# Experts' entry and exit reordered, norms given rooms of their own, 24 modulation columns moved, and three unread products added

## The edit

It has five parts.

- Router: the logits of the first 128 tokens are formed ahead of the second half's sums; the first gather waits for the selection (pick) alone and the weights are waited for afterwards; three products of 512 columns, whose results nothing reads, follow the last small products of the router.
- Columns: 24 of layer b0's 48 modulation columns are loaded and multiplied in the first pair of the experts instead of in layer a1; GpSimd issues the loads once the first expert block has landed.
- Scatter: both experts of a pair are summed in PSUM, so that four banks instead of eight are added into x; in the last pair the tokens go half by half, and the first half's squares for the norm behind are formed within the loop.
- y of the narrow expert is copied out by ScalarE and VectorE, a half each; the route's update stands ahead of the last scatter.
- Small norms: mk and kn work in a room of their own (the unused gates), mk's sums and mq's rotation stand inside the first product of mv, kn's sums one unit later, and one attention starts one slot later.

```diff
-EARLY_MODS = 48
+EARLY_MODS = 24
+ROUND_MODS = (48 - EARLY_MODS) // 2
...
-            slots[33] += [items for n in sorted(mid) for items in mid[n]]
+            slots[33] += [ph("logits")] + [items for n in sorted(mid) for items in mid[n]]
...
-        n_mk = small_norm(B + "mk", "mk", 4, f"{pre}_bk_g", 1.0 / 64, 2, ("tmp", 0, 1024), mat="blk64",
-                          need=landed(mk) + [("n_scaled", B + "mq")], sum_after=[("n_scaled", B + "mq")],
-                          y_after=[("n_done", B + "mq")], post=("rope", "64"), turn=0,
+        n_mk = small_norm(B + "mk", "mk", 4, f"{pre}_bk_g", 1.0 / 64, 2, ("g1", 0, 1024), mat="blk64",
+                          need=landed(mk), sum_after=[("n_read", B + "mq")], post=("rope", "64"), turn=0,
...
-        n_kn = small_norm(B + "kn", "kn", 4, f"{pre}_kn_g", 1.0 / 64, 0, ("tmp", 0, 1024), mat="blk64",
-                          need=landed(kn) + [("n_done", B + "qn")], sum_after=[("n_done", B + "qn")])
+        n_kn = small_norm(B + "kn", "kn", 4, f"{pre}_kn_g", 1.0 / 64, 0, ("g1", 0, 1024), mat="blk64",
+                          need=landed(kn) + [("n_done", B + "mk")], sum_after=[("n_read", B + "qn")])
...
-        slots[10] += [ph("n_sq", nm=n_mk), ph("n_turn", nm=n_mq), ph("n_rope", nm=n_mq)]
-        slots[11] += [ph("n_sum", nm=n_mk), ph("n_fin", nm=n_mk)]
+        slots[10] += [ph("n_sq", nm=n_mk), ph("n_rope", nm=n_mq), ph("n_fin", nm=n_mk)]
+        mv[0]["mid"] = {4: [ph("n_sum", nm=n_mk), ph("n_turn", nm=n_mq)]}
...
-        slots[18] += [ph("n_sum", nm=n_kn), ph("n_fin", nm=n_kn)]
+        slots[19] += [ph("n_sum", nm=n_kn), ph("n_fin", nm=n_kn)]
...
-        m_at = (13, 15, 17, 19, 20, 21, 22, 23, 24, 25)
+        m_at = (14, 16, 18, 20, 21, 22, 23, 24, 25, 26)
...
+                for n in range(3):                                   # TensorE, router
+                    mm(psum[:, n, :], con("ident"), R["h"].rearrange("p k t -> p (k t)")[:, 0:512], start=True, stop=True)
...
+                if q == 0:                                           # TensorE, gather, ahead of the weights
+                    need(("first_weigh",))
...
             def scatter(r, q):
+                rows = 96 if q else P
                 pe.wait_ge(vector_round, r.at("r_back", q))
-                for n in range(2):
...
+                pe.wait_ge(scalar_round, r.at("r_half", q, 0))
+
+                def both(o, c, tokens):
+                    mm(o, y_e[0][0:rows, c * P:(c + 1) * P], back[0][0:rows, tokens], start=True, stop=False)
+                    return mm(o, y_e[1][:, c * P:(c + 1) * P], back[1][:, tokens], start=False, stop=True)
+
+                for u in range(4):
+                    b = bank_at[q, "back", u]
+                    o = bank_of(r, b)
+                    if q < PAIRS - 1:
+                        tiles = [(o[:, j * T:(j + 1) * T], 2 * u + j, slice(0, T)) for j in range(2)]
+                        side = u // 2
+                    else:
+                        side = u % 2
+                        tiles = [(o[:, f * P:(f + 1) * P], 4 * side + f, slice(u // 2 * P, (u // 2 + 1) * P)) for f in range(4)]
+                    if side:
+                        pe.wait_ge(vector_round, r.at("r_half", q, 1))
+                    for tile in tiles:
+                        last = both(*tile)
...
-                need(("h_tok", 1, 1), ("first_weigh",))
+                need(("h_tok", 1, 1), ("first_pick",))
...
-                for half in range(2):                                # ScalarE, pair
-                    A(y_e[1][:, half * 512:(half + 1) * 512], sbank(2 + 2 * half), ACT.Copy).then_inc(
-                        scalar_round, r.step(("r_half", q, half)))
+                A(y_e[1][:, 0:512], sbank(2), ACT.Copy).then_inc(scalar_round, r.step(("r_half", q, 0)))
+                if q == PAIRS - 1:
+                    act.wait_ge(vector_round, r.at("r_added", 0))
+                    A(x_room(dict(room="m", half=0))[0], R["x"][:, :, 0:P], ACT.Square).then_inc(
+                        scalar_round, r.step())
...
+                    if q == 0 and 3 <= at < 3 + 2 * ROUND_MODS:      # VectorE, pair, behind each step
+                        ada_column(at - 3)
...
+                pool.wait_ge(round_loaded[0], 16)                    # GpSimd
+                with pool.Fori(0, n_passes) as p:
+                    with pool.Fori(0, 2) as e:
+                        seen = (p * 2 + e) * ROUND_MODS
+                        for j in range(ROUND_MODS):
+                            if j >= MODS:
+                                pool.wait_ge(mods_used, seen + (j - MODS + 1))
+                            pool.dma_start(mod_in[:, j % MODS, :], arrays["mods"][2, e * ROUND_MODS + (EARLY_MODS + j)]).then_inc(
+                                round_mod_loaded[j % MODS], 16)
+                        pool.wait_ge(mods_used, seen + ROUND_MODS)
```

More of the change, by code:

```diff
@@ L128 @@
 PHASES = ("n_sq", "n_sum", "n_fin", "n_turn", "n_rope", "h_prep", "h_span", "h_mul", "h_mm", "h_post", "h_out",
-          "a_load", "a_soft", "a_weigh", "a_turn", "a_out", "a_copy", "lam_in", "lam_sum", "lam_out", "c_sub",
+          "a_load", "a_soft", "a_weigh", "a_turn", "a_out", "a_copy", "lam_in", "lam_sum", "lam_out", "c_sub", "logits",
           "rope_tables", "tables", "consts", "mod_cols", "acol", "x_sq", "x_sum", "x_fin", "x_mul", "x_aff")
@@ L442, in make_plan @@
             plan.append(dict(kind="experts"))
-            plan.extend(whole_norm("b0m", 2, "b0_mix_g", 0, "b", []))
+            plan.extend(whole_norm("b0m", 2, "b0_mix_g", 0, "m", []))
             mid = None
@@ L483, in make_plan @@
         n_qn = small_norm(B + "qn", "qn", 4, f"{pre}_qn_g", 1.0 / 64, 0, ("tmp", 0, 1024), mat="blk64",
-                          need=landed(uq[:2]) + [("n_done", B + "mk")], sum_after=[("n_done", B + "mk")])
-        n_kn = small_norm(B + "kn", "kn", 4, f"{pre}_kn_g", 1.0 / 64, 0, ("tmp", 0, 1024), mat="blk64",
-                          need=landed(kn) + [("n_done", B + "qn")], sum_after=[("n_done", B + "qn")])
+                          need=landed(uq[:2]) + [("n_done", B + "mq")], sum_after=[("n_done", B + "mk")])
+        n_kn = small_norm(B + "kn", "kn", 4, f"{pre}_kn_g", 1.0 / 64, 0, ("g1", 0, 1024), mat="blk64",
+                          need=landed(kn) + [("n_done", B + "mk")], sum_after=[("n_read", B + "qn")])
         n_qp = small_norm(B + "qp", "qp", 2, f"{pre}_qr_g", 1.0 / 32, 0, ("soft", 1536, 2048), mat="blk32",
-                          need=landed(uq[2:]), sum_after=[("n_done", B + "kn")], post=("rope", "32"), turn=1)
+                          need=landed(uq[2:]), sum_after=[("n_read", B + "kn")], post=("rope", "32"), turn=1)
         n_ca = small_norm(B + "ca", "ca", 4, f"{pre}_ln_g", 1.0 / 512, 2, ("tmp", 0, 1024), total=True,
@@ L539, in make_plan @@
         taps = [ph("tap", layer=l, tap=i, need=[("conv_gate_used", u["g"]) for u in cg]) for i in range(CONV_W)]
-        for i, n in ((6, 3), (7, 3), (8, 3), (9, 1), (10, 1), (11, 1), (12, 1), (20, 2), (21, 2), (22, 2), (23, 2),
+        for i, n in ((6, 3), (7, 3), (8, 3), (9, 2), (11, 1), (12, 1), (20, 2), (21, 2), (22, 2), (23, 2),
                      (24, 2), (25, 2), (26, 2), (27, 2), (28, 2)):
@@ L651, in bank_numbers @@
             put(q, "down_w", part)
-        for kind in "wn":
-            for u in range(4):
-                put(q, "back_" + kind, u)
+        for u in range(4):
+            put(q, "back", u)
     return at
@@ L711, in build @@
             off += nt * T
+        gates_at = 18 * T
         R["g0"], R["g1"], R["g2"] = R["gates"][:, 0:8, :], R["gates"][:, 8:16, :], R["gates"][:, 16:24, :]
@@ L742, in build @@
         hid_flat = work[:, off:off + D_FE]
+        hid_at = off
         off += D_FE + D_FE // 2
@@ L766, in x_room @@
         def x_room(it):
-            base, half = hb if it["room"] == "a" else temp2, it["half"]
+            base, half = {"a": hb, "b": temp2, "m": hid_at}[it["room"]], it["half"]
             sq = work[:, base:base + 2048].rearrange("p (a t) -> p a t", t=T)[:, :, half * P:(half + 1) * P]
@@ L782, in room @@
                 return {"hb": hb, "tmp": tmp1, "soft": tmp1 + 2048}[name]
-            return {"tmp": temp2, "soft": temp2 + 2560}[name]
+            return {"tmp": temp2, "soft": temp2 + 2560, "g1": gates_at + 8 * T}[name]
         def soft(ln):
@@ L836, in build @@
         book.restart()
-        ring_open = sem("ring_open")
+        ring_open, mods_used = sem("ring_open"), sem("mods_used")
+        round_mod_loaded = [sem(f"round_mod{i}_loaded") for i in range(MODS)]
         tensor_round, scalar_round, vector_round = sem("tensor_round"), sem("scalar_round"), sem("vector_round")
@@ L993, in unit @@
                     for k in range(kt):
+                        for item in it.get("mid", {}).get(k, ()):
+                            (n_sum if item["kind"] == "n_sum" else n_turn)(item["nm"])
```

(61 more changed lines are left out.)

## What the kernel has to compute

```python
# first block, layer l (moe in layer 1)
ada = silu(c) @ ada_w[l] + ada_b[l]
x = x + g1 * token_mixer(rmsnorm(x, norm_mix_g[l]) * (1 + sc1) + sh1, ...)
h = rmsnorm(x, norm_ffn_g[l]) * (1 + sc2) + sh2
x = x + g2 * (swiglu(h, ...) if l == 0 else moe_swiglu(h, ...))

def moe_swiglu(t, router, w1, w3, w2):
    vals, idx = lax.top_k(t @ router, 2)
    wts = softmax(vals)
    comb = sum(one_hot(idx, 8) * wts[..., None], axis=1)
    for e in range(8):
        out = out + comb[:, e:e+1] * swiglu(t, w1[e], w3[e], w2[e])

# second block, layer l
mod = silu(c_2) @ w_mod_2[l] + b_mod_2[l]        # 48 columns of 128
x = x + g1 * token_mixer_2(rms_norm(x, g) * (1 + sc1) + sh1, ...)
x = x + g2 * channel_mixer(rms_norm(x, g) * (1 + sc2) + sh2, ...)

def token_mixer_2(h, ...):                       # its small norms
    q_a = rms_norm(q_lat, g) @ w_uq              # ql, then qn and qp
    kv  = rms_norm(kv_lat, g) @ w_ukv            # kl, then kn and va
    q_nope, q_pe = rms_norm(q_a[..., :64], g), rope(rms_norm(q_a[..., 64:], g))
    k_nope = rms_norm(kv[..., :64], g)
    q_b = apply_rope(rms_norm(qkv[0], g))        # mq
    k_b = apply_rope(rms_norm(qkv[1], g))        # mk
    ...
```

## Where the time went without the edit

| what | value |
|---|---|
| time, median of 3 runs | 2811.8 us (2810.11 to 2812.09) |
| profiled execution | 2808.96 us, span 2806.8 us |
| PE busy | 2740.6 us (98%) |
| DVE, ACT busy | 944.4 us, 532.4 us |
| loads of all weights | 706.66 MB, mean 252 GB/s |
| a column's load and VectorE product | 512 KB; 1279 ns |
| layer a1's mixer, 560 to 764 us | PE busy 191.91 of 204.00 us, DVE 145.57 us |
| router, 764 to 797 us | PE busy 25.47 of 33.00 us, granted clock 0.72 |
| first gather, from 796.97 us | 10.10 us; the later ones 7.34 us |
| first load of expert weights issued | 796.40 us |
| waits of PE in b1's norms | 1.43, 1.47, 1.21, 4.56 us |

### Profiler output for the unedited kernel

One profiled execution on the slowest core, in us unless ns is written; L12 is line 12 of the kernel. 1 busy time (PEld: TensorE's weight loads), 2 busy tenths in 40 slices (PEclk: granted clock), 3 DMA queues, 4 the chain that ended last, 5 costly groups with the idle time before them and its releaser, 6 DMA issues.

```text
span 2806.8 us, 45811 instructions
## 1 busy us (share of the span) xinstructions
PE 2740.6 (98%) x19537; PEld 2139.6 (76%) x19537; DVE 944.4 (34%) x2191; ACT 532.4 (19%) x1116; POOL 94.1 (3%) x181
## 2 busy tenths in 40 slices
PE   7999999999889999999999999899999998999999
PEld 6789988978788745555555548688988996889888
DVE  2654332487520000001001004564355235633330
ACT  3332100323120001101101103333122023231210
POOL 0000110011100000000000000000011000000000
PEclk9999999999989999999999999999999999999999
DMA  9536665566669988999999975233376543334432
GB/s 383 192 123 230 262 258 214 224 245 234 205 268 427 387 357 352 427 426 394 426 426 390 425 339 212 105 121 112 137 276 243 208 167 109 117 120 157 166 113 98
DMA packets 70330, 706.66 MB, mean 252 GB/s; under 512 B 7793, under 2 KB 8049, under 8 KB 31601
## 3 DMA queue, kind: packets, MB, share of 16 engines
q1 hardware_dynamic: 44640, 610.92, 54.4%
q0 software_dynamic: 25488, 92.81, 9.3%
HBM read 702.65 MB, written 1.05 MB: 251 GB/s over the span
## 4 chain that ended last, share of the span: by engine, by line
PE 66%; DMA 2%; DVE 2%; ACT 1%; issue 0%; DVEq 0%; ACTq 0%; SPq 0%
PE psum L970 29%; PE psum L1214 8%; PE psum L1226 7%; PE psum L985 4%; PE psum L1197 4%; PE psum L1264 3%; PE psum L1290 2%; DMA work<-in_m 2%; PE psum L1258 2%; PE psum L1171 1%; PE psum L1235 1%; PE psum L1034 1%; PE psum L1307 1%; PE psum L1120 1%; PE psum L994 1%; PE psum L1084 1%
## 5 line engine op out<-in xcount | busy, mean ns | idle before, releaser
L970 PE MATMUL psum<-hT,ring 128*128 128x256 f32 x4544 | 995.0, 380 | 3.2 <-DVE hT L1807 1.6
L970 PEld LDWEIGHTS psum<-hT,ring 128*128 128x128 f32 x4544 | 859.7, 190 | 126.0 <-ACT work L1548 2.7
L970 PE MATMUL psum<-work,ring 128*128 128x256 f32 x1624 | 356.4, 381 | 8.9 <-DVE hT L1803 8.2
L970 PEld LDWEIGHTS psum<-work,ring 128*128 128x128 f32 x1624 | 308.8, 191 | 53.8 <-DVE hT L1803 9.5
L1214 PE MATMUL psum<-ring,work 128*32 128x256 f32 x2880 | 186.5, 380 | 0.0
L2338 POOL DMA_DIRECT2D mod_in<-in_mods x176 | 93.4, 531 | 2536.1 <-DVE ada L2217 2491.2
L2217 DVE CUSTOM_DVE_ANT_0 mod_in<-mod_in,c_rows,cols 128x1024 f32<-128x1024 f32 x128 | 160.0, 1279 | 53.5 <-DMA mod_in<-in_mods 46.3
L2183 DVE TENSOR_TENSOR work<-work,psum 128x128 f32<-128x128 f32 x119 | 34.3, 288 | 414.3 <-ACT work L1587 414.3
L985 PE MATMUL psum<-hT,ring 128*128 128x128 f32 x1408 | 163.6, 278 | 3.1 <-DMA ring<-in_w_in 2.2
L985 PEld LDWEIGHTS psum<-hT,ring 128*128 128x128 f32 x1408 | 161.8, 194 | 3.8 <-DMA ring<-in_w_in 2.3
L1226 PE MATMUL psum<-ring,work 128*64 128x256 f32 x1280 | 147.0, 382 | 0.0
(11 more groups left out here) (248 smaller groups left out, 2517.1 us busy)
## 6 DMA issues: line engine op xcount, KB each, us to landing
ring<-in_m SPq DMA_DIRECT2D x112, 2048.0 KB, 16.2
work<-in_m SPq DMA_DIRECT2D x56, 2048.0 KB, 17.2
ring<-in_w_in SPq DMA_DIRECT2D x46, 2048.0 KB, 8.3
mod_in<-in_mods POOLq DMA_DIRECT2D x176, 512.0 KB, 5.3
ring<-in_up SPq DMA_DIRECT2D x22, 2048.0 KB, 7.8
ring<-in_f SPq DMA_DIRECT2D x11, 2048.0 KB, 8.9
ring<-in_down SPq DMA_DIRECT2D x16, 1408.0 KB, 6.9
ring<-in_w_o SPq DMA_DIRECT2D x8, 2048.0 KB, 8.5
```

The costliest lines, as they stand in the source:

```text
L970: last = mm(gbank(it["bank"])[:, j, :], wt[:, k, col0 + j * P:col0 + (j + 1) * P], rhs[:, k0 + k, :], start=(n == 0), stop=(n == total - 1))
```

## Measured

| | before | after |
|---|---|---|
| median of 20 runs | 2808.78 us | 2804.15 us |
| range of the runs | 2806.78 to 2813.82 us | 2802.13 to 2808.73 us |
| profiled execution | 2808.96 us, span 2806.8 us | 2803.82 us, span 2802.0 us |
| PE busy | 2740.6 us | 2741.5 us |

What follows compares the result with a forecast made beforehand. TensorE was taken to bound the kernel nearly everywhere. The sum was 2811.8 - 17 (norms) - 3 (exit) - 2 (router) - 3 (layer a1) + 11 (columns) = 2798 us, range 2785 to 2812.

Steps and rivals of the forecast that it cites:

- The columns among the experts: First pair of experts: 30 us of added column transfer, of which some 11 us come out as TensorE waits for expert weights.
- Layer a1: Layer a1's mixer: losing 24 VectorE products gives perhaps 3 us of its 12 idle ones.
- The small norms: Norms of b0 and b1: reasons of all four TensorE waits go, four fifths counted, 17 us for both layers.
- The exit and the router: Behind the experts, fewer additions into x and earlier squares save 3 us; in the router, earlier logits and gather save 2 us.
- the unread products: Router, ahead of the first gather: the products whose results nothing reads fall into a wait and are free.
- The way to a slower kernel: Later expert pairs make up none of the 30 us, gains stay 25: 2817 us; slower by over 0.2% given chance 0.11.

## Afterwards

### Why the prediction was right in its range and wrong in its sum

The kernel got 4.6 us faster by the medians (ratio 0.9985, 0.9979 to 0.9991), because 24 columns of 0.5 MB were moved from a layer where they delayed TensorE by about 16 us to a pair of experts where they delay it by 22 us, while the other parts gained about 11 us together. The prediction had foreseen 14 us: the time, 2804.15 us, lies in its range, but the likeliest outcome was put at a gain of over 0.2%, and it was 0.15%, an outcome that had been given a chance of 0.12. That the time came so near was in part luck: layer a1 gave 13 us more than its estimate, while the columns cost 11 us more and the small norms gave 12 us less, and the kernel before took 3 us less in twenty runs than in the three that the sum starts from.

**The columns among the experts: the step that failed.** It was argued that of the columns' 30 us of transfer all but 11 us would fall into unused time of the queues, most of it in the pair behind, and that these 11 us would come as waits for expert weights. Measured were 21.9 us: the first pair took 251.6 instead of 229.7 us, and 229.8 us with the columns back in their old layer. The amount of transfer was right. The cost of the bytes was put a little low, and a second cost was left out: what VectorE holds up while it waits for the columns.

What made TensorE wait is shown in two parts. With the loads alone, neither awaited nor used by VectorE, the pair took 244.4 us: 14.7 us by the bytes, nearly all as waits for expert weights, whose blocks landed in 28.9 us instead of 13.6. About half of the transfer did stay hidden in that run, which moved 426 instead of 406 GB/s in the first pair and 408 instead of 388 in the second. The Trainium skill, "DMA: Bandwidth & Descriptors", "Queues, rings and completion order", says that each DMA engine alternates between the queues that have work, a packet at a time. The trace agrees with that: around the up products of the first pair the weights' queue had 83.5% of the engines' time beside the columns' queue, against 99.1% before.

The other 7.2 us, by difference, come with VectorE, which waits about 4.6 us for each late column ahead of products that TensorE needs. With the full change TensorE stood 10.6 us for VectorE and 6.4 us for weights in that pair, and ran slower behind the two longest waits. That VectorE is busy for only 37 of 154 us there is of no help, since its order is fixed. With an eighth of the bytes and every wait and product kept, the pair took 229.8 us and the kernel 2782.5 us, so the products themselves cost nothing that shows.

**Layer a1: mis-sized.** The loss of 24 VectorE products was put at 3 us of 12 idle ones. It gave about 16: TensorE's waits of 12.0 us for the gated products went to 0.2 us, and with them a lower clock behind the longest. Before, VectorE waited there for a column's load and then made the product (L1803) that TensorE waited for:

```profile
711.84 1.28 DVE L2217 CUSTOM_DVE_ANT_0 mod_in<-mod_in,work,cols 128x1024 f32<-128x1024 f32 x1 [5.13 <-DMA mod_in<-in_mods]
...
713.05 0.69 DVE L1803 TENSOR_TENSOR hT<-psum,work 128x512 f32<-128x512 f32 x1
```

```profile
713.79 8.86 PE L970 MATMUL psum<-work,ring 128*128 128x256 f32 x32 [5.11 <-DVE hT L1803]
```

These 32 product instructions took 8.86 us at a granted clock of 0.81, against 7.07 us elsewhere. With all columns back the waits were 11.3 us again. VectorE stood at columns there, partly for their loads and partly for their products; no run tells the two apart in this layer. In both places VectorE's fixed order puts a column, with its wait, ahead of a product that TensorE needs.

**The small norms: mis-sized by a new wait.** All four waits of each layer were expected to go, for a gain of 17 us in both layers. They did go, but the second block gained 4.9 us, because the attention's steps were moved one slot later in the same edit. Its second softmax then stands on VectorE behind the norm of qn, and TensorE waits 4.62 us for it in each layer and runs slowly behind it, at a granted clock of 0.57 in the first of them. With the steps in their earlier slots the second block took 5.9 us less; waits of 1.21 and 2.35 us in each layer and of 0.8 us in one came instead, 7.9 us in both layers. So even the better order leaves part of the waits, and the norms and the attention share VectorE's one order.

**The exit and the router: about right.** 3 us were expected behind the experts: from the last scatter to the second block's first product 14.5 us passed instead of 18.7, as the sums for the norm start earlier and run at a granted clock of 1.00 instead of 0.57; the pairs ahead of it took 1.0 us more. In the router 2 us were expected and 2.9 us came. That the unread products fall into a wait and are free was almost right: they end as the gather begins, hold it back by 0.95 us, and pay for that with a gather of 7.56 us instead of 9.99 us. Of the 1.5 us that this leaves, 0.67 us reach the first up product, which then waits 0.66 us for its weights; that is below what the runs resolve.

**The way to a slower kernel** that was named, that all 30 us of transfer come out as waits, did not happen: 21.9 us came out, and a third of them in a way that it did not name. By itself the move of the columns did make the kernel slower, by 0.18% (0.08% to 0.27%).

### What to carry to other kernels

Idle share of a queue in a later stretch is not full room for work put into an earlier one: 30 us of added transfer cost 14.7 us of waits here, with 17 us of unused share in the pair behind. Ask in which stretch the wait will fall, and whether the engine that waits has slack there. Work that is not urgent, put between urgent instructions of an in-order engine, costs the wait for its own data and not only its 1.28 us. That was so where the columns were put (7.2 of 21.9 us), and the traces show the same order of things where they were taken from (16 us gained). When one edit frees a wait, look at what now stands next in order on the engine that was waited for.

### What the runs showed of the hardware

In the first pair two queues that were full together moved 422 to 428 GB/s, little more than the weights' queue had moved alone (416 GB/s at share 1.00): most of the added loads' time was taken from the weights, and a 2 MB block's landing went from 13.6 to 29.2 us. The Trainium skill, "HBM Reference", "Specifications (TRN2)", puts a core that streams alone at about 425 GB/s, bounded by its 16 DMA engines; the trace agrees with that.

TensorE's first gather ran at a granted clock of 0.74 (797 to 808 us, before) after 5.1 us of idleness, and at 0.97 (780 to 788.6 us, after) when unread products filled that idleness; with the change but without these products it ran at 0.72 after 4.2 us of idleness. The two levels are 1.2 and 2.4 GHz, and these stretches are mixtures of them. The same 64 instructions took 10.10, 7.56 and 9.99 us.
